# Order of two ScalarE steps in the attention loop of a 2-layer hybrid encoder step: exponential of the scores before the copy of the turned probabilities

**Trace summary.** How to read it: one execution, slowest core, us unless ns; L and a number is a source line. 1 busy time by engine, 2 the same in 40 slices (tenths; PEclk the granted TensorE clock), 3 DMA queues, 4 the chain that set the end, 5 groups by cost and what they waited for, 6 DMA issues and landing times.

```text
span 1577.2 us, 33890 instructions
## 1 busy us (share of the span) xinstructions
PE 1512.7 (96%) x14202; PEld 1432.7 (91%) x14202; DVE 1034.2 (66%) x1750; ACT 680.5 (43%) x1204; POOL 830.7 (53%) x466
## 2 busy tenths in 40 slices
PE   6999999999999999999999999999999999999997
PEld 6889788799999999999998897888999999999996
DVE  6865456646848567586677645665488594756965
ACT  6621434345444344454455224343454443434543
POOL 3344111175866849477533431113659577594963
PEclk9999999999999999999999999999999999999999
DMA  6211011243241413222322100113332324142122
GB/s 202 78 44 43 15 57 41 50 118 93 81 134 52 137 54 102 87 68 96 101 79 64 46 29 28 57 45 58 106 106 84 105 68 138 49 137 67 54 81 84
DMA packets 44983, 123.80 MB, mean 78 GB/s; under 512 B 10976, under 2 KB 15840, under 8 KB 44576
## 3 DMA queue, kind: packets, MB, share of 16 engines
q1 hardware_dynamic: 44688, 119.86, 25.3%
q10 hardware_dynamic: 144, 1.78, 0.3%
HBM read 117.86 MB, written 3.76 MB: 77 GB/s over the span
## 4 chain that ended last, share of the span: by engine, by line
PE 74%; DVE 18%; ACT 4%; issue 3%; DMA 1%; SPq 0%; DVEq 0%; ACTq 0%
PE psum_p L1797 36%; PE psum_t L1852 17%; PE psum_p L1866 6%; PE psum_t L1902 6%; DVE conv_out L1325 2%; PE psum_p L1831 1%; PE psum_p L2045 1%; PE psum_p L2025 1%; PE psum_t L2013 1%; PE psum_t L2018 1%; PE psum_t L1886 1%; ACT w_high L921 1%; DVE squares L1738 1%; DMA raw<-w_units 1%; DVE w_sums L1585 1%
## 5 line engine op out<-in xcount | busy, mean ns | idle before, releaser
L1797 PE MATMUL psum_p<-hidden,w_high 128*128 128x272 f32 x3680 | 619.2, 290 | 6.9 <-POOL w_rest L798 2.3
L1797 PEld LDWEIGHTS psum_p<-hidden,w_high 128*128 128x128 f32 x3680 | 520.8, 188 | 10.8 <-POOL w_rest L798 5.5
L798 POOL TENSOR_TENSOR w_rest<-raw,w_high 128x1024 fp32r<-128x1024 f32 x112 | 276.6, 2473 | 417.0 <-ACT w_high L921 416.8
L1797 PE MATMUL psum_p<-hidden,w_rest 128*128 128x272 f32 x1840 | 380.3, 288 | 0.0
L1797 PEld LDWEIGHTS psum_p<-hidden,w_rest 128*128 128x128 f32 x1840 | 288.9, 188 | 0.0
L810 POOL TENSOR_TENSOR w_rest<-w_sums,w_high 128x512 fp32r<-128x512 f32 x128 | 207.8, 1648 | 93.3 <-DVE w_sums L1581 55.3
L1852 PE MATMUL psum_t<-hidden_split_a,w_high 128*128 128x272 f32 x896 | 177.9, 289 | 11.3 <-issue 7.7
L921 ACT ACTIVATE w_high<-raw 128x1024 fp32r<-128x1024 f32 x112 | 117.9, 1054 | 152.8 <-PE psum_p L1797 112.6
L1852 PE MATMUL psum_t<-hidden_split_b,w_high 128*128 128x272 f32 x896 | 177.0, 288 | 0.4 <-DVE hidden_split_b L1597 0.4
L1852 PEld LDWEIGHTS psum_t<-hidden_split_a,w_high 128*128 128x128 f32 x896 | 140.2, 188 | 14.3 <-issue 14.3
L1852 PEld LDWEIGHTS psum_t<-hidden_split_b,w_high 128*128 128x128 f32 x896 | 140.3, 188 | 0.8 <-DVE hidden_split_b L1597 0.8
(11 more groups left out here) (306 smaller groups left out, 2625.4 us busy)
## 6 DMA issues: line engine op xcount, KB each, us to landing
raw<-w_units SPq DMA_DIRECT2D x146, 512.0 KB, 3.6
raw_more<-w_units SPq DMA_DIRECT2D x64, 512.0 KB, 3.5
x<-x_t SPq DMA_DIRECT2D x8, 272.0 KB, 6.3
y_t<-y SPq DMA_DIRECT2D x8, 272.0 KB, 2.2
constants<-consts ACTq DMA_DIRECT2D x1, 1737.5 KB, 9.6
ple_in<-p_t SPq DMA_DIRECT2D x2, 544.0 KB, 10.8
constants<-consts SPq DMA_DIRECT2D x1, 1088.0 KB, 5.5
w_kv<-w_kv SPq DMA_DIRECT2D x2, 256.0 KB, 5.2
```

Of the source, the lines that this page charges most:

```text
L798: mark(pool.tensor_tensor(wlo_at(l, s, 2), raw_at(l, u), whi_at(l, s, 2).bitcast(F32), ALU.subtract), lo_done)
L1797: ins = pe.matmul(pp[:, 2 * b + h, 0:HALF], w(l, s, 2)[:, cols(k)], rhs[:, k, part, h * HALF:(h + 1) * HALF], start=(n == 0 and z == 0), s ...
```

**Timings so far.**

- time, median of 3 runs: 1579.12 us (1578.43 to 1582.49)
- profiled execution's own time, and its span: 1579.12 us, 1577.2 us
- busy: TensorE, weight load, VectorE, ScalarE, GpSimd: 96%, 91%, 66%, 43%, 53%
- granted TensorE clock, mean: 0.995
- chain that ended last, by engine: PE 74%, DVE 18%, ACT 4%, issue 3%, DMA 1%

**Computes.**

```python
def block(x, ...):                        # twice, for 512 prompt tokens and 32 sample tokens
    hn = rmsnorm(x, norm_mix)
    (g_qkv, ..., s_q, s_k, s_v, m_qn, m_qr, m_ckv, m_kr, c_x, c_b, c_c) = split_columns(hn @ w_in)
    o_a = gated_delta_chunked(...)        # chunks of 64 tokens, a recurrence over chunks
    o_b = sink_attention(...)             # window 128, with sinks
    o_c = mla_attention(...)              # latent attention, blocks of 128 queries
    o_d = c_b * causal_dwconv(sc_full, sconv_w, t)
    x = x + concatenate([o_a, o_b, o_c, o_d]) @ w_out
    x = x + square(relu(rmsnorm(x, norm_mlp) @ mlp_w1)) @ mlp_w2
    x = x + (pl @ ple_w_proj) * sigmoid(rmsnorm(x, norm_ple) @ ple_w_gate)

# both attentions, per head and block of queries
s = scores(q, k);  e = exp(s - max(s));  probs = e / sum(e);  out = probs @ v
```

**Modification.** ScalarE's two steps in one iteration change places: the exponential of task n is issued ahead of the copy of the turned probabilities of task n-3. Nothing else changes: no work, semaphore, buffer or order on another engine.

```diff
                     elif item == "task":
+                        if n < N_TASKS:
+                            exp_scores(l, n)
                         if 3 <= n < N_TASKS + 3:
                             copy_probs(l, n - 3)
-                        if n < N_TASKS:
-                            exp_scores(l, n)
                     elif item == "part" and p[0] == PARTS - 1:
                         high(l, n + SPLIT)
```

**Estimate beforehand.** The prediction took TensorE to bound the loop. To a start of 1579.1 us it added 9.4 us, 8.2 for the largest place in two layers and 1.2 for smaller cases, giving 1588.5 us, range 1583.5 to 1592.5.

**After the run.** Run time went up by 0.76%.

The changed kernel is slower: 1594.33 us median of 7 executions (1588.35 to 1595.43) against 1580.73 us (1578.43 to 1583.81) of the kernel before, a ratio of 1.0076 with a 95% interval of 1.006 to 1.0091. The profiled execution took 1590.0 us. Slower by over 0.3% was forecast, with 1588.5 us and a range up to 1592.5; the median lies 1.8 us above that range.

The account below looks back on a forecast made before the run.

Parts of the forecast that it names:

- TensorE bounds the loop, so only its waits count: First layer's loop: TensorE busy 114.2 of 118 us, so time changes only where it waits, or stops waiting, for ScalarE.
- Where VectorE keeps pace the later copy costs nothing: In such iterations: exponential about half a microsecond sooner, copy as much later but unneeded before the next iteration; no effect.
- The largest place: Turn of 295.49 us waits for a copy ending about 300.35: 4.9 less 0.8 us, 4.1 per layer, 8.2 for two.
- The term of 1.2 us for small waits and VectorE's drift: Smaller late cases earlier in the loop, and VectorE starting some pieces later, should bring about 1.2 us more.
- No term for the granted clock: The prediction had TensorE at full granted clock in the loop and added no time for a clock change.
- The strongest counter-case: Loop waits, 3.8 us per layer: lateness absorbed, a fifth won in both layers, 1577.6 us; within 0.3% had 12%.

Follow-up runs that it names:

- the second comparison: The changed kernel measured again without any further change, against the kernel before: 1590.83 us median (1590.29 to 1593.03) against 1580.42 us, ratio 1.0072.

**Why the prediction was right in its mechanism and its sign, and too low in its time.**

Forecast were 1588.5 us, in a range of 1583.5 to 1592.5; the median of seven executions is 1594.3 us.

**The main cause.** The swap put ScalarE's copy of the turned probabilities of task n-3 behind the exponential of task n, which needs VectorE's maximum of task n. TensorE's next turn needs that copy, because all turned probabilities share one PSUM bank. Where VectorE is late, TensorE now stands. In the trace TensorE's wait for this copy grew from 1.5 to 13.3 us, the waits of the output projection for VectorE shrank from 2.9 to 1.2 us, and the span grew by 11.0 us, with TensorE's busy time nearly unchanged (1512.7 and 1513.2 us). The swap in one iteration of 38, the one behind VectorE's tails, gave by itself a wait of 4.9 us in each layer and 1590.9 us against 1580.4. With the swap kept everywhere and only that one maximum taken ahead of the tails, the time was 1584.7 us, and the longest wait for the copy fell from 3.0 to 1.2 us.

**TensorE bounds the loop, so only its waits count: right.** TensorE's work stayed the same and the time rose with its waits. The earlier exponentials won nothing that could be seen: among TensorE's waits in the kernel before there is none for an exponential.

**Where VectorE keeps pace the later copy costs nothing: right.** Of the 37 turns that follow another task's copy in a layer, 6 wait for it in the changed kernel, one of which (0.8 us) did so before. In all 6 the exponential ahead of the copy had itself waited for VectorE's maximum, 1.3 to 4.6 us. With all iterations but the worst swapped, the time was 1585.5 us, with five waits in a layer of at most 1.2 us.

**The largest place, 4.9 us less 0.8 us per layer, 8.2 us in all: right in size for that place alone.** The prediction had the turn behind the last late maximum wait 4.9 us, of which 0.8 us were already lost to a wait for VectorE. Swapped alone this place gave a wait of 4.9 us. In the full change the lateness was 6.4 us at that turn (from 295.49 to 301.88), not 4.9, since VectorE's maximum itself moved by 1.4 us: a piece of VectorE that waits for TensorE's last input projection came later, and the maximum stands behind it.

**The term of 1.2 us for small waits and VectorE's drift: too small, a step that failed.** The prediction put 1.2 us over both layers for the smaller late maxima and for VectorE starting some pieces later. The span grew by 11.0 us where the sum had 8.2 + 1.2 = 9.4, so by difference this term came to 2.8 us.

**No term for the granted clock: the other step that failed, though its share in the median is inferred.** The prediction took TensorE "at full granted clock" from the row of the loop before the change and put the clock at nothing in its sum. A wait of 3 us in TensorE is one behind which the clock can fall: in the changed kernel's profile it went from 2.4 to 1.2 GHz for 3.4 us behind the longest wait, and the same work then took 4.27 us instead of 2.72, so 1.55 us more. Such falls lie behind 4 of 6 of the waits of 3.0 or 4.9 us in the profiles, and at the same place behind none of 6 where the wait was absent. In the total of these profiles it made no net difference: the one of the kernel before (1579.1 us) and that of the changed kernel (1590.0 us) both have two falls of that length and a mean of 0.995.

The clock can therefore explain only what the median of the executions has above the profiled one. Executions of the changed kernel run from 1587.5 us at a mean clock of 0.997 to 1596.7 us at 0.991, and 0.006 of 1590 us is 9.5 us. The first median, 1594.3 us at a clock of 0.993, lies 4.3 us above its own profiled execution at 0.995, and 0.002 of 1590 us is 3.2 us. That these 4.3 us are clock is inferred and not shown: no execution near 1595 us was traced, and in the second comparison the slowest of four, 1593.0 us, had the highest clock. Against the kernel before, the clock's share is smaller: its ten executions in a second comparison had 0.9944 in the mean, the changed kernel's twenty 0.9935, about 1.4 us. With the lost clock taken off (time times mean clock, an estimate) the two kernels lie at about 1571 and 1582 us, 11 us apart, which is the growth in the traces.

In the second comparison the changed kernel had 0.995 in the mean and took 1590.8 us against 1580.4, which is within the forecast range, so which side of 1592.5 us a median falls on is partly luck: ten of the first twenty executions lie below it.

**Also left out: the kernel before is itself spread.** The sum started from 1579.1 us, one median of three; the medians of 7 and 10 executions were 1580.7 and 1580.4 us. With 1580.7 for a start, the miss of 5.8 us (1594.3 against 1588.5) parts into 1.6 us of start, 1.6 us that the sum sized too small (11.0 against 9.4 in the traces) and 2.6 us that no trace shows, for which the clock is the likeliest cause. The first two alone would have given 1591.7 us, inside the range.

**The strongest counter-case, 1577.6 us, in which later idle time absorbs the lateness and the earlier exponentials win something: did not come.** Later idle time absorbed only the 0.8 us per layer that the sum had already counted.

**What to carry to other kernels.**

When two steps of an in-order engine change places, list what each step waits for: the step moved behind inherits the other's waits, and so does every engine that waits for it. Look for the iterations in which the inherited wait is late, not for the average, and follow the lateness once around the loop through the other engines. If the engine that bounds the kernel gets a new wait of some microseconds, add a term for its clock and widen the range upward, since the clock may fall behind the wait in one execution and not in the next.

**What was not expected of the hardware.**

The clock's fall is not tied to a place: of two waits of 2.96 and 2.95 us in one execution, one was followed by 3.4 us at half clock and the other by none, and in another execution of the same kernel it was the other way round. With a wait of 4.94 us, which ended at 300.7 us, the clock fell shortly before the wait's end and stayed at half until about 306.9 us, 6.8 us in all, twice the usual length. The means of the granted clock, 0.997 to 0.991, look like nothing, but they are 9.5 us of 1590.
